# Second layer's output projection, norms and MLP on 264 instead of 280 columns in the second half of the tokens

## The edit

In the second layer's output projection, norms and MLP, the second half ends where the meta tokens begin, at column 544 instead of 560. Every operation there on that half has 264 columns: matmuls, PSUM reads, squares, sums, norm factors, updates and the store. The first half, and everything up to the second layer's mixer, stay at 280. The counts and the order of the instructions stay, and so do the weight loads.

```diff
+        LIVE = [slice(0, HALF), slice(HALF, META0)]
+        def cols(name, h):
+            return (LIVE if name in ("out1", "mlp1") else COLS)[h]
+        def wide(name, h):
+            return slice(0, cols(name, h).stop - cols(name, h).start)
...
-        def output_pe(pe, bank, par, f, h):
+        def output_pe(pe, name, bank, par, f, h):
+            c = cols(name, h)
             for k in range(KB):
-                mm = product(pe, ps[:, bank, 0:HALF], par, f * KB + k, xhi[:, k, COLS[h]], xlo[:, k, COLS[h]],
+                mm = product(pe, ps[:, bank, wide(name, h)], par, f * KB + k, xhi[:, k, c], xlo[:, k, c],
                              k == 0, k == KB - 1)
...
-                            mm = product(pe, ps[:, m % 8, 0:HALF], par, d * 4 + k, dhi[:, k, COLS[h]],
-                                         dlo[:, k, COLS[h]], k == 0, k == 3)
+                            mm = product(pe, ps[:, m % 8, wide(name, h)], par, d * 4 + k, dhi[:, k, cols(name, h)],
+                                         dlo[:, k, cols(name, h)], k == 0, k == 3)
...
-                    dve.tensor_tensor(out, ps[:, m % 8, 0:HALF], out, ALU.add).then_inc(S["d_ev"], 1)
+                    dve.tensor_tensor(out, ps[:, m % 8, w], out, ALU.add).then_inc(S["d_ev"], 1)
...
-                                        r_out[:, h:h + 1, :].to_broadcast([P, 4, HALF]), ALU.mult)
+                                        r_out[:, h:h + 1, w].to_broadcast([P, 4, w.stop]), ALU.mult)
...
-                    pool.dma_start(y_out[:, 4 * b:4 * b + 4, COLS[h]], hT[:, 4 * b:4 * b + 4, COLS[h]]).then_inc(S["out"], 16)
+                    pool.dma_start(y_out[:, 4 * b:4 * b + 4, LIVE[h]], hT[:, 4 * b:4 * b + 4, LIVE[h]]).then_inc(S["out"], 16)
...
-_OUTS = [(P, KB, N_TOK), (P, 8, N_TOK), ...
+_OUTS = [(P, KB, META0), (P, 8, N_TOK), ...
```

More of the change, by code:

```diff
@@ L339, in first_pair_pe @@
                         for f in range(2):
-                            mm = product(pe, ps[:, 4 * h + 2 * par + f, 0:HALF], par, f * KB + k, xhi[:, k, COLS[h]],
-                                         xlo[:, k, COLS[h]], k == 0, k == KB - 1)
+                            mm = product(pe, ps[:, 4 * h + 2 * par + f, wide(name, h)], par, f * KB + k,
+                                         xhi[:, k, cols(name, h)], xlo[:, k, cols(name, h)], k == 0, k == KB - 1)
                             if k == KB - 1:
@@ L370, in pair4_pe @@
                         pe.wait_ge(S["ev"], EV[name] + (n + 1 if i == 1 and n < 4 else i * 8 + n - 3))
-                        output_pe(pe, n % 4, par, f, h)
+                        output_pe(pe, name, n % 4, par, f, h)
                         beside(n)
@@ L381, in pair_pe @@
                         pe.wait_ge(S["ev"], i * 8 + (EV[name] + n - 7))
-                        output_pe(pe, n, par, f, h)
+                        output_pe(pe, name, n, par, f, h)
                         if beside:
@@ L412, in factor_dve, with sums_pe, factor_act @@
             return beside
-        def sums_pe(pe, src, h, bank):
-            pe.matmul(ps[:, bank, 0:HALF], ones, src[:, 0, COLS[h]], start=True, stop=False)
-            return pe.matmul(ps[:, bank, 0:HALF], ones, src[:, 1, COLS[h]], start=False, stop=True)
+        def sums_pe(pe, name, src, h, bank):
+            w, c = wide(name, h), cols(name, h)
+            pe.matmul(ps[:, bank, w], ones, src[:, 0, c], start=True, stop=False)
+            return pe.matmul(ps[:, bank, w], ones, src[:, 1, c], start=False, stop=True)
         def post_sums_pe(pe, name, h, bank):
             pe.wait_ge(S["o_T"], 2 * POST[name] + h + 1)
-            sums_pe(pe, sq, h, bank).then_inc(S["o_ss"], 1)
+            sums_pe(pe, name, sq, h, bank).then_inc(S["o_ss"], 1)
         def pre_sums_pe(pe, name, h, bank):
             pe.wait_ge(S["p_T"], 2 * NORM[name] + h + 1)
-            sums_pe(pe, sq, h, bank).then_inc(S["p_ss"], 1)
-        def factor_act(act, ready, n, r, h, bank, done):
+            sums_pe(pe, name, sq, h, bank).then_inc(S["p_ss"], 1)
+        def factor_act(act, name, ready, n, r, h, bank, done):
+            w = wide(name, h)
             own_act[0] += 1
             act.wait_ge(S[ready], n)
-            act.activation(r[:, h], ps[:, bank, 0:HALF], ACT.Ln, bias=eps[:, 0:1], scale=1.0 / D).then_inc(S["act"], 1)
+            act.activation(r[:, h, w], ps[:, bank, w], ACT.Ln, bias=eps[:, 0:1], scale=1.0 / D).then_inc(S["act"], 1)
             act.wait_ge(S["act"], own_act[0])
-            act.activation(r[:, h], r[:, h], ACT.Exp, scale=-0.5).then_inc(S[done], 1)
+            act.activation(r[:, h, w], r[:, h, w], ACT.Exp, scale=-0.5).then_inc(S[done], 1)
         own_act = [0]
         def post_factor_act(act, name, h, bank):
-            factor_act(act, "o_ss", 2 * POST[name] + h + 1, r_out, h, bank, "o_rs")
+            factor_act(act, name, "o_ss", 2 * POST[name] + h + 1, r_out, h, bank, "o_rs")
         def pre_factor_act(act, name, r, h, bank):
-            factor_act(act, "p_ss", 2 * NORM[name] + h + 1, r, h, bank, "p_rs")
+            factor_act(act, name, "p_ss", 2 * NORM[name] + h + 1, r, h, bank, "p_rs")
         def x_hi_act(act, name, L, g, h, ks):
@@ L448, in x_hi_act @@
                         act.wait_ge(S["h_up"], 4 * (NORM[name] - 1) + 2 * h + k // 4 + 1)
-                act.activation(xhi[:, k, COLS[h]], hT[:, k, COLS[h]], ACT.Copy, scale=gn[:, L, g, k:k + 1])\
+                act.activation(xhi[:, k, cols(name, h)], hT[:, k, cols(name, h)], ACT.Copy, scale=gn[:, L, g, k:k + 1])\
                    .then_inc(S["x_hi"], 1)
         def x_lo_dve(dve, name, L, g, h, ks=range(KB)):
+            c = cols(name, h)
             for k in ks:
                 dve.wait_ge(S["x_hi"], 16 * NORM[name] + 8 * h + k + 1)
-                dve.scalar_tensor_tensor(xlo[:, k, COLS[h]], hT[:, k, COLS[h]], gn[:, L, g, k:k + 1],
-                                         xhi[:, k, COLS[h]].bitcast(f32), ALU.mult, ALU.subtract).then_inc(S["x_lo"], 1)
@@ L458, in x_squares_act @@
-        def x_squares_act(act, h):
-            act.activation(sq[:, :, COLS[h]], hT[:, :, COLS[h]], ACT.Square).then_inc(S["p_sq"], 1)
+                dve.scalar_tensor_tensor(xlo[:, k, c], hT[:, k, c], gn[:, L, g, k:k + 1],
+                                         xhi[:, k, c].bitcast(f32), ALU.mult, ALU.subtract).then_inc(S["x_lo"], 1)
+        def x_squares_act(act, name, h):
+            c = cols(name, h)
+            act.activation(sq[:, :, c], hT[:, :, c], ACT.Square).then_inc(S["p_sq"], 1)
@@ L461, in x_tree_dve @@
         def x_tree_dve(dve, name, h):
             dve.wait_ge(S["p_sq"], 2 * NORM[name] + h + 1)
-            own.link(dve.tensor_tensor(sq[:, 0:4, COLS[h]], sq[:, 0:4, COLS[h]], sq[:, 4:8, COLS[h]], ALU.add))
-            dve.tensor_tensor(sq[:, 0:2, COLS[h]], sq[:, 0:2, COLS[h]], sq[:, 2:4, COLS[h]], ALU.add).then_inc(S["p_T"], 1)
+            c = cols(name, h)
+            own.link(dve.tensor_tensor(sq[:, 0:4, c], sq[:, 0:4, c], sq[:, 4:8, c], ALU.add))
+            dve.tensor_tensor(sq[:, 0:2, c], sq[:, 0:2, c], sq[:, 2:4, c], ALU.add).then_inc(S["p_T"], 1)
@@ L466, in y_act @@
         def y_act(act, name, L, g, src, n, blk, h):
-            act.activation(sq[:, blk, COLS[h]], src, ACT.Square).then_inc(S["o_sq"], 1)
-            act.activation(pj[:, blk, COLS[h]], src, ACT.Copy, scale=gn[:, L, g, blk:blk + 1]).then_inc(S["o_ev"], 1)
+            c = cols(name, h)
+            act.activation(sq[:, blk, c], src, ACT.Square).then_inc(S["o_sq"], 1)
+            act.activation(pj[:, blk, c], src, ACT.Copy, scale=gn[:, L, g, blk:blk + 1]).then_inc(S["o_ev"], 1)
         def y_add_dve(dve, name, n, h, b):
@@ L473, in y_add_dve @@
             dve.wait_ge(S["o_sq"], 16 * POST[name] + n)
-            ins = dve.tensor_tensor(sq[:, 0:2, COLS[h]], sq[:, 0:2, COLS[h]], sq[:, b:b + 2, COLS[h]], ALU.add)
+            c = cols(name, h)
+            ins = dve.tensor_tensor(sq[:, 0:2, c], sq[:, 0:2, c], sq[:, b:b + 2, c], ALU.add)
             if b == 6:
@@ L482, in h_update_dve @@
             dve.wait_ge(S["o_rs"], 2 * POST[name] + h + 1)
-            quad = lambda t, b: t[:, 4 * b:4 * b + 4, COLS[h]]
+            w = wide(name, h)
+            quad = lambda t, b: t[:, 4 * b:4 * b + 4, cols(name, h)]
             for b in range(2):
@@ L502, in start_act @@
             split_hi(act, 0, 1)
-            x_squares_act(act, 0)
+            x_squares_act(act, "even", 0)
             act.wait_ge(XLD[1], 16)
             x_hi_act(act, "even", 0, 0, 1, range(KB))
-            x_squares_act(act, 1)
+            x_squares_act(act, "even", 1)
             act.wait_ge(S["rows1"], 1)
@@ L607, in out_pe @@
                         pe.wait_ge(S["o_ev"], O0 + n + 1)
-                        output_pe(pe, out_bank(name, n), par, f, h)
+                        output_pe(pe, name, out_bank(name, n), par, f, h)
                         if n == 4:
@@ L617, in y @@
                 act.wait_ge(S["done"], D0 + n + 1)
```

(47 more changed lines are left out.)

## The computation

```python
for layer in range(DEPTH):                       # DEPTH = 2
    g = norm_gains[layer]
    xn = _rms(h, g[0])
    mix = mixer[layer](xn) @ w_out[layer]        # layer 0: mLSTM + stick-breaking, layer 1: GLA
    h = h + _rms(mix, g[1])
    h = h + _rms(_mlp(_rms(h, g[2]), w_up[layer], w_down[layer]), g[3])
y_prompt = hp[:, META_PAD + N_META:]             # prompt tokens alone
return y_prompt, hs, ...                         # hs: the sampled tokens

def _mlp(x, w_up, w_down):
    h = jax.nn.relu(x @ w_up)
    return (h * h) @ w_down
```

## Baseline

| | |
|---|---|
| Time, median of 3 (lowest to highest) | 1624.83 us (1622.98 to 1625.43) |
| Span of the profiled execution | 1624.6 us |
| Mean granted TensorE clock | 0.990 |
| TensorE matmul busy | 1565.5 us (96%) |
| TensorE weight load busy | 1415.0 us (87%) |
| VectorE busy | 882.4 us (54%) |
| ScalarE busy | 598.8 us (37%) |
| Chain that ended last | PE 81%, DVE 10%, ACT 3%, DMA 3% |
| Products of a weight tile with `xhi`/`xlo` | 2112 x 3 matmuls of 280 columns |
| Products of a weight tile with `dhi`/`dlo` | 1024 x 3 matmuls of 280 columns |

### Its profile

One profiled execution on the slowest core, in us unless ns is written; L12 is line 12 of the kernel. 1 busy time (PEld: TensorE's weight loads), 2 busy tenths in 40 slices (PEclk: granted clock), 3 DMA queues, 4 the chain that ended last, 5 costly groups with the idle time before them and its releaser, 6 DMA issues.

```text
span 1624.6 us, 31527 instructions
## 1 busy us (share of the span) xinstructions
PE 1565.5 (96%) x12414; PEld 1415.0 (87%) x12414; DVE 882.4 (54%) x1578; ACT 598.8 (37%) x959; POOL 94.8 (6%) x173
## 2 busy tenths in 40 slices
PE   7899999999989999999999999999999999999996
PEld 6788986444469999999999989988899999999995
DVE  5555564557535644444443756877666443544445
ACT  5222324554525432222232734354554232222324
POOL 0000002324220000000000000000000000000000
PEclk9999999999999999999999999999999999999998
DMA  5312228899762122221222311223321222322211
GB/s 184 105 69 89 88 85 298 309 331 360 260 252 87 70 104 69 87 101 56 101 77 78 113 56 54 104 83 114 130 104 53 105 77 77 103 77 77 103 52 57
DMA packets 50602, 195.14 MB, mean 120 GB/s; under 512 B 7405, under 2 KB 9614, under 8 KB 36690
## 3 DMA queue, kind: packets, MB, share of 16 engines
q1 hardware_dynamic: 35938, 139.49, 24.4%
q0 software_dynamic: 14576, 54.41, 8.8%
HBM read 182.19 MB, written 11.68 MB: 119 GB/s over the span
## 4 chain that ended last, share of the span: by engine, by line
PE 81%; DVE 10%; ACT 3%; DMA 3%; issue 1%; SPq 1%; POOLq 0%; POOL 0%; DVEq 0%; ACTq 0%
PE ps L311 23%; PE ps L313 22%; PE ps L312 22%; DMA kbuf<-in_k_cache_dram 2%; DVE wlo L300 2%; PE ps L1353 2%; SPq L1332 1%; PE ps L1380 1%; ACT whi L296 1%; PE ps L1588 1%; DVE s0b L2369 1%; PE ps L1546 1%; PE ps L1492 1%; PE ps L416 0%; DMA raw<-in_weights_dram 0%
## 5 line engine op out<-in xcount | busy, mean ns | idle before, releaser
L311 PE MATMUL ps<-xhi,whi 128*128 128x280 f32 x2112 | 625.9, 296 | 22.8 <-DVE wlo L520 11.1
L313 PE MATMUL ps<-xhi,wlo 128*128 128x280 f32 x2112 | 618.5, 293 | 0.0
L312 PE MATMUL ps<-xlo,whi 128*128 128x280 f32 x2112 | 617.4, 292 | 0.0
L311 PEld LDWEIGHTS ps<-xhi,whi 128*128 128x128 f32 x2112 | 400.5, 190 | 32.3 <-issue 18.8
L312 PEld LDWEIGHTS ps<-xlo,whi 128*128 128x128 f32 x2112 | 400.0, 189 | 0.5
L313 PEld LDWEIGHTS ps<-xhi,wlo 128*128 128x128 f32 x2112 | 400.2, 189 | 0.0
L300 DVE TENSOR_TENSOR wlo<-raw,whi 128x2048 fp32r<-128x2048 f32 x97 | 222.2, 2291 | 189.4 <-ACT whi L296 188.7
L296 ACT ACTIVATE whi<-raw 128x2048 fp32r<-128x2048 f32 x96 | 183.6, 1912 | 381.5 <-PE ps L313 381.5
L311 PE MATMUL ps<-dhi,whi 128*128 128x280 f32 x1024 | 299.1, 292 | 5.1 <-DVE wlo L300 4.6
L313 PE MATMUL ps<-dhi,wlo 128*128 128x280 f32 x1024 | 298.7, 292 | 0.0
L312 PE MATMUL ps<-dlo,whi 128*128 128x280 f32 x1024 | 297.9, 291 | 0.0
(11 more groups left out here) (412 smaller groups left out, 1425.0 us busy)
## 6 DMA issues: line engine op xcount, KB each, us to landing
raw<-in_weights_dram SPq DMA_DIRECT2D x98, 1024.0 KB, 4.8
kbuf<-in_k_cache_dram SPq DMA_DIRECT2D x128, 256.0 KB, 5.1
vbuf<-in_v_cache_dram POOLq DMA_DIRECT2D x128, 256.0 KB, 8.1
s0b<-in_gla_in_dram POOLq DMA_DIRECT2D x4, 1024.0 KB, 5.1
out_dram<-s0b POOLq DMA_DIRECT2D x4, 1024.0 KB, 6.3
hT<-in_x_dram SPq DMA_DIRECT2D x2, 1120.0 KB, 9.3
out_dram<-pj POOLq DMA_DIRECT2D x2, 1120.0 KB, 8.8
hT<-in_x_dram POOLq DMA_DIRECT2D x2, 1120.0 KB, 13.6
```

The costliest lines, as they stand in the source:

```text
L311: pe.matmul(out, whi[:, par, t, :], hi, start=first, stop=False)
L312: pe.matmul(out, whi[:, par, t, :], lo, start=False, stop=False)
L313: return pe.matmul(out, wlo[:, par, t, :], hi, start=False, stop=last)
```

## Timing with the edit

Change in run time: -0.42%.

| | before | after |
|---|---|---|
| Time, median (lowest to highest) | 1624.92 us (1622.98 to 1625.43, 4 runs) | 1618.05 us (1616.29 to 1620.43, 4 runs) |
| Span and own time of the profiled execution | 1624.6 us, 1624.83 us at the median | 1618.8 us, 1620.43 us |
| Mean granted TensorE clock | 0.990 | 0.987 |
| Ratio, 95% interval | | 0.9958 (0.9941 to 0.9975) |

The kernel became faster by 6.9 us, 0.42%; the interval runs from 4.1 to 9.6 us. The forecast was 12.0 us.

The account below looks back on a forecast made before the run. TensorE's matmuls were taken to bound the kernel: 1656 shortened matmuls give 11.0 us (12.1 if scaling), wide sums about 0.1, the tail about 0.5, stated as 11.7, up to 12.8 us. Predicted 1612.9 us, within 1610.5 to 1617.5.

Parts of the forecast that it names:

- What bounds the kernel: Second MLP: TensorE's matmuls fill all 60 us of a window at the full granted clock, 2.4 GHz.
- The size for one matmul: Second half's matmuls, 128.2 ns apart at 280 columns: 16 columns fewer save 6.7 ns, 7.3 if the whole distance scales.
- The rival, a weight load that sets the pace: Weight load sets the 128 ns distance; only the tail gains, time near 1624.3 us; chance of within 0.2%: 0.07.
- The step that failed first: Second MLP: VectorE busy 27 us and ScalarE 17 of a 60 us window; no term for waits.
- The second step that failed: Second MLP: window at the full granted clock, 2.4 GHz; no term for clock drops.
- The tail: Second half's VectorE and ScalarE pieces in the tail lose a few per cent each, about 0.5 us together.
- The range: Whole kernel: time within 1610.5 to 1617.5 us around the predicted 1612.9 us.

Follow-up runs that it names:

- the first comparison: The changed kernel against the kernel before, first timing: 1618.05 us against 1624.92 us, ratio 0.9958.
- The three comparisons: The changed kernel, unaltered, timed three times against the kernel before: 1618.05, 1617.51 and 1617.34 us; ratios 0.9958, 0.9943 and 0.9951.
- the later two: The changed kernel timed again twice with no edit, against the kernel before: 1617.51 us (ratio 0.9943) and 1617.34 us (ratio 0.9951).

## Review

### Why the prediction was too large

Forecast were 1612.9 us, 12 us less than before; measured were 1618.05 us, 6.9 us less. The main cause of the measured outcome is the shorter distance of the second half's matmuls: 128.9 ns fell to 121.9 ns, for 1728 matmuls. What kept it from 12 us are two things on the path that were taken as unchanged, a wait for VectorE and TensorE's clock, 3 us together, and scatter in the first comparison, 2 us. From the 9001st matmul, ahead of the first narrowed one, to the end the kernel before took 461.1 us, and the changed one 452.1 us in two profiles and 452.7 us in the first.

- **What bounds the kernel: right.** TensorE was said to set the time in the second MLP. The stretch from the 9001st to the 12393rd matmul, which is from the output projection into the tail, shrank from 441.6 to 432.8 us, and with the low half of the second MLP's weights cut to 2 of 16 tiles in both kernels from 438.6 to 427.0 us.
- **The size for one matmul: slightly small.** The forecast read one matmul every 128.2 ns from 468 in 60 us, a count that takes in those that overlap the ends; it is 128.9 ns. It had 6.7 ns for 16 columns, 7.3 if the whole distance scaled. It was 7.0 ns, so that the 1656 matmuls that it counted make 11.6 us instead of 11.0. Its terms add up to 11.6 to 12.7 us, where it says 11.7 to 12.8.
- **The rival, a weight load that sets the pace: wrong.** With 256 columns the distance fell on to 117.8 ns.
- **The step that failed first: that busy shares of 27 and 17 us in a 60 us window leave the waits as they were.** The forecast had no term for them. In each group of the MLP, ScalarE and VectorE split two slabs of weights and evacuate four up tiles, and TensorE covers that chain with the rest of the up tiles and half of the first half's down tiles. From the start of the first `whi` to the matmul that needs the second `wlo` the chain took 12.09 us (1377.98 to 1390.07) before and 11.95 us (1377.17 to 1389.12) after. From the same start to the matmul ahead of the wait TensorE took 11.89 us before (to 1389.87) and 11.57 us after (to 1388.74): its cover lost 0.32 us and the chain only 0.14 us. So the wait grew by 0.18 us in each of six groups, 1.05 us. At the start of the MLP a new wait for the low half of the activations (`xlo`) cost 0.4 us, the first down product and the last group lost 0.1 and 0.2 us more, and the long wait of the first group gave 0.3 us back. That is 1.4 us in sum.
- **The second step that failed: that the clock stays full.** The forecast took the full clock of the MLP's windows over without a term for drops. In the first MLP group TensorE stands 2.3 us for the low half of the weights, and 0.5 to 1.0 us later runs 3.4 us at 1.2 GHz. That cost 1.5 us in each of three profiles with the change, and never came in two without it. The narrowed matmuls up to the 12393rd, 54 more than the forecast counted, gain 11.9 us; 1.4 us of waits, 1.5 us of clock and 0.2 us spread over the other matmuls leave the 8.8 us. The link to the wait is shown in part: with VectorE's split cut to 2 of 16 tiles the wait began at the same distance behind the drop before it, lasted 1.0 us, and no drop followed, in one profile. Why the longer wait of 2.6 us before the change is followed by none isn't settled. Its length alone does not decide.
- **The tail: right.** VectorE's pieces got shorter, a pair of products from 2.57 to 2.44 us. From the first of the last 72 matmuls to the end it was 26.7 us before and 26.2 us in two profiles after; 0.5 us was forecast. In the first profile after, the last sums ran in large part at the lower clock and it was again 26.7 us.
- **The range: too narrow at its upper end.** It ended at 1617.5 us, 0.6 us under the result. The change is worth 9.0 us by the two profiles without a drop in the last sums. The three comparisons gave 6.9, 9.3 and 8.0 us. All timings together have means of 1626.3 us (52 runs, 1620.6 to 1632.6) and 1617.7 us (18 runs, 1612.5 to 1624.2), 8.6 us apart. So that the first comparison fell just outside the range, and the later two did not, is scatter as far as the runs show; the 3 us of waits and clock are not. Work that the change does not touch scatters: the 9001st matmul started anywhere between 1159.9 and 1166.9 us in five profiles. Up to it the clock stood at its lower level for 13.7 to 23.9 us in drops, and TensorE waited 2.2 to 4.0 us for the attention's transfers of keys.

### What to carry to other kernels

Fewer columns on a TensorE-bound stretch pay by the distance of matmuls times their number, but look up what the shortened work was covering: a wait of 0.07 us in the trace marks a chain that is just hidden, and what its cover loses beyond what the chain loses comes back as a wait (0.32 us against 0.14 us here, and 0.18 us of wait). A busy share of 45% on the other engine says nothing about that; the chain from one handover to the next does. And before a change of half a per cent is judged, time identical code many times: here single timings of the kernel before spread over 12 us, more than the effect.

### What the runs showed of the hardware

- A matmul of fp32r data with a weight load of its own stands 128.9, 121.9 and 117.8 ns from the next at 280, 264 and 256 columns. So 12.2, 11.9 and 11.1 ns come on top of one column a cycle at 2.4 GHz.
- A change that only narrowed instructions brought a drop of the clock with it, in the same place of the program in every profile. The wait of the first MLP group, by where it began, counted from the start of the clock's drop before it (at 954 to 960 us), and by the distance between the matmuls on its two sides: at 282.2 us and 2.6 us long in both profiles without the change, no drop; at 280.1 to 280.6 us and 2.3 us long in the three with it, a drop; at 280.1 us and 1.0 us long in the changed kernel with 2 of 16 tiles of the low half made, no drop; at 279.5 us and 2.1 us long with 256 columns, no drop. So at one place the longer wait had the drop behind it and the shorter had not, and the longest wait, at another place, had none. That the place matters is likely by this, but no run moves a wait and keeps its length.
- Drops elsewhere, in identical code, differed from profile to profile: up to the 9001st matmul between 53 and 94 matmuls started at the lower level in drops, in the five profiles of the two kernels. At the program's start 14 to 18 matmuls started before the clock first rose. The Trainium skill, page "TensorE: Matmul & The Clock Gate", section "What's actually happening", says that the number of slow matmuls at the start differs from run to run of the same kernel; these traces agree.
